# The last norm of a decoder layer: shift folded into the residual, output shared by three engines, small tables loaded only as far as they are read

## The chip, the cores and the metric

The kernel runs on the 8 cores of one Trainium2 chip. Every core computes its own output tokens and reads the whole set of weights from HBM; the cores do not exchange data. The time is device microseconds (us) of the slowest core. The profile is one execution, and the rows shown are those of its slowest core, core 4.

## What is computed

One layer of a hybrid decoder for 256 prompt tokens and 8 sequences of 8 new tokens, in fp32 with D = 2048. A core owns 32 prompt tokens, 2 halo tokens before them and 8 new tokens, 42 columns in all (R = 42). Cut to what matters here:

```
mod = silu(c) @ w_ada + b_ada            # shift, scale, gate, twice
u   = x * (1 + scale1) + shift1
attention A (forgetting, cached pages) and retention B (rotary, decay tables) on u @ w_in
merged = sigmoid(gA) * (oA @ w_pa) + sigmoid(gB) * (oB @ w_pb)
x   = LN(ALPHA * x + gate1 * (merged @ w_o))          # norm 0
h   = gelu(causal_dwconv3(a)) * b,  [a, b] = (x * (1 + scale2) + shift2) @ w_up
y   = LN(ALPHA * x + gate2 * (h @ w_down)) = (v - mean) * rstd * ln2_g + ln2_b   # norm 1, the last
```

## The kernel before

**The weight stream.** All weights stand in HBM in the order in which they are used, as 696 chunks of 128 x 1024 fp32 (512 KB). SyncE (SP) loads them one after the other into 13 buffers (`raw`, RAW = 13), 17 from the merge on; a buffer is loaded again once TensorE has raised `used` for the chunk that was in it (`load`, L503). SP also loads `x` and two tables among the chunks: `consts` (128 x 2341: identity, `eps`, decay, `cross`, rope tables) and `few` (84 x 1302: mask, heads, small sums), both behind chunk RAW + 20 (L515, L516). The nine small loads at the start (b_ada, pages, row_no, ln, w_f, b_f, state, w_conv, s_conv) are issued by GpSimd (POOL) ahead of its memsets, and two gathers of the cached logf follow.

**The order of work.** `schedule()` writes one list of entries; every engine walks it and takes its own. An entry `("chunk", n, ...)` is TensorE work on chunk n; the others follow it by a number of chunks (`at(n + k, ...)`). An `ada`, `q`, `g`, `a` or `b` unit gathers 8 chunks into a PSUM bank of 512 columns. ScalarE (ACT) copies the bank to `row_buf` (`rows_of`, L728), TensorE turns the four 128 x 128 blocks (`turn`, L1240), VectorE (DVE) adds the halves (`use`, L943).

In the middle of the kernel the tile units (`ka`, `va`, `kr`, `vr`) multiply all 266 tokens: ACT and DVE split a chunk into `w_hi` and `w_lo`, and TensorE runs three matmuls for each block.

**The norms.** `o` and `down` are the matmuls ahead of the two norms. Their output is four groups g of 4 blocks x 42 columns (168 columns), in four PSUM banks. Group g is complete after chunks 2g and 2g + 1 of the last unit. For each group: row copy on ACT, turn on TensorE, then on DVE the sum of halves (`added`), times the gate (`gated`, L890), `r = ALPHA * before + gated` (L974), and `r = r - shift` (L890), where the shift is an estimate of the mean from group 0. ACT squares the group (L882), and TensorE sums `r` and `sq` over the partitions by a matmul with `ln_mean` (`norm_sum`). The turn of group 2 stands behind the last chunk, next to the turn of group 3. After the sums DVE makes mean and variance, ACT the square root (L885), DVE the reciprocal (L1113). In the last norm the output of 16 blocks is shared by DVE (blocks 0 to 10) and POOL (blocks 11 to 15): minus mean, times ln2_g, times rstd, plus ln2_b, each step an instruction of its own on each engine. SP stores the two parts (L530) and waits for them.

Of the kernel before, what the change touches and what calls it, by code (L numbers as in the profile page):

```python
# [18 lines left out]
ALU = mybir.AluOpType  # L19
# [13 lines left out]
TS = 8  # L33
# [32 lines left out]
Y_DVE, Y_POOL = slice(0, 11), slice(11, KD)  # L66
# [51 lines left out]
def schedule():  # L118
# [127 lines left out]
def build(nc, a):  # L246
# [137 lines left out]
    with ctx:  # L384
# [37 lines left out]
        added_free = [sem("added_free0"), sem("added_free1")]  # L422
        heads_zero, heads_made, bias_hi_made = sem("heads_zero"), sem("heads_made"), sem("bias_hi_made")
# [59 lines left out]

        def tile_bank(name, h):

            return ACC[TILES.index(name)] if h == 0 else TILE[TILE_NO[name, h] % 2]
# [9 lines left out]
        def _(sp):  # L496
# [35 lines left out]
            sp.wait_ge(out_done, 3 * 16)  # L532

        @block.gpsimd
        def _(pool):
            pool.dma_start(b_ada[:], a["b_ada"]).then_inc(small_in, 16)
            pool.dma_start(pages[:], a["pages"].partition_broadcast(P)).then_inc(idx_in, 16)
            pool.dma_start(row_no[:], a["row_no"]).then_inc(idx_in, 16)
            pool.dma_start(ln[:], a["ln"]).then_inc(late_in, 16)
            pool.dma_start(w_f[:], a["w_f"]).then_inc(late_in, 16)  # L540
            pool.dma_start(b_f[:], a["b_f"].partition_broadcast(P)).then_inc(late_in, 16)
            pool.dma_start(state[:], a["state"]).then_inc(late_in, 16)
            pool.dma_start(w_conv[:], a["w_conv"]).then_inc(late_in, 16)
            pool.dma_start(s_conv[:], a["s_conv"]).then_inc(late_in, 16)
# [9 lines left out]
            pool.wait_ge(idx_made, 1)  # L554
            settle(pool)
            for g in range(NPG):
# [986 lines left out]
```

## Time and profile before

| | us |
|---|---|
| median of 3 runs | 1157.39 |
| the three runs | 1156.52, 1157.39, 1213.85 |
| the profiled execution | 1154.44 |
| its span, slowest core | 1152.0 |
| spans of the 8 cores | 1144.8 to 1152.0 |

| engine | busy us | share of the span |
|---|---|---|
| TensorE (PE) matmul | 945.9 | 82% |
| TensorE weight load (PEld) | 415.9 | 36% |
| VectorE | 184.2 | 16% |
| ScalarE | 184.1 | 16% |
| GpSimd | 135.2 | 12% |

The DMA engines moved 374.32 MB at a mean of 325 GB/s over the span; the chain of work that ended last lies 56% in DMA and 41% in TensorE. The third run of the kernel before stands some 57 us above the other two and is left aside below. The page gives the shape of the whole span; the stretch view gives busy time, granted TensorE clock and GB/s of a window; the timeline gives each instruction with its start.

### The profile page before, as it was taken

Reading aid. Unit: us, or ns where it says so; the run is one execution under the profiler, and the core shown is the slowest. Engines: PE = TensorE matmul, PEld = TensorE weight load, DVE = VectorE, ACT = ScalarE, POOL = GpSimd, SP = SyncE. Lnnn points to the kernel's source line nnn. Section 1 sums busy time; section 2 is a strip of 40 time slices with the busy share of each in tenths; the row PEclk is TensorE's granted clock in tenths of the full one; section 3 lists DMA queues with packets and bytes.
Section 4 is the critical chain, followed back from the end, with each engine's and each line's share of the span. In section 5 each row is a group of like instructions: output and inputs, shape, how many; then the busy total and the mean of one; then the engine's idle time right before and its main releaser. Section 6 shows DMA issues by size and latency. Waiting matters only on the chain.

```text
span 1152.0 us, 12210 instructions; the slowest of 8 cores (1144.8 to 1152.0 us)
## 1 busy us (share of the span) xinstructions
PE 945.9 (82%) x4926; PEld 415.9 (36%) x4926; DVE 184.2 (16%) x370; ACT 184.1 (16%) x359; POOL 135.2 (12%) x275
## 2 busy tenths in 40 slices
PE   5667789999999999999997777777777767776775
PEld 0115186556656656667642112111111111111112
DVE  0001122222323322222231103000000000000003
ACT  0001133322222222332221001100000000000001
POOL 3110230201000010111112001111011101110111
PEclk9888989999999999999999999999999999999899
DMA  9999999999999999999999999999999999999995
GB/s 272 337 331 335 328 329 315 308 336 301 337 323 339 324 337 331 324 342 324 327 340 329 332 334 328 336 331 331 331 336 333 327 332 334 331 325 343 329 328 184
DMA packets 103976, 374.32 MB, mean 325 GB/s; under 512 B 11938, under 2 KB 13518, under 8 KB 103666
## 3 DMA queue, kind: packets, MB, share of 16 engines
q1 hardware_dynamic: 102802, 370.62, 97.4%
q0 software_dynamic: 1120, 2.93, 1.0%
q8 instruction: 39, 0.64, 0.2%
q14 instruction: 15, 0.12, 0.0%
HBM read 371.67 MB, written 1.84 MB: 324 GB/s over the span
## 4 chain that ended last, share of the span: by engine, by line
DMA 56%; PE 41%; DVE 1%; SPq 1%; ACT 1%; issue 0%; POOL 0%; POOLq 0%; DVEq 0%; ACTq 0%
DMA raw<-in_w 56%; PE bank L1131 38%; PE bank L1240 1%; PE bank L1137 1%; SPq L503 1%; DVE w_lo L890 1%; ACT w_hi L728 0%; PE bank L1332 0%; DVE r L890 0%; ACT k_swap L728 0%; SPq L516 0%; SPq L515 0%; POOL r L570 0%; DVE added L943 0%; POOLq L384 0%
## 5 line engine op out<-in xcount | busy, mean ns | idle before, releaser
L1131 PE MATMUL bank<-raw,rows 128*64 128x512 f32 x1152 | 303.6, 626 | 75.5 <-DMA raw<-in_w 73.6
L1131 PE MATMUL bank<-raw,c_silu_of 128*32 128x512 f32 x768 | 162.4, 644 | 45.3 <-DMA raw<-in_w 38.8
L1131 PE MATMUL bank<-u_lo,w_hi 128*128 128x266 f32 x512 | 155.2, 303 | 13.7 <-DVE w_lo L890 13.7
L1131 PEld LDWEIGHTS bank<-raw,rows 128*64 128x64 f32 x1152 | 64.6, 137 | 256.3 <-DMA raw<-in_w 184.1
L1131 PE MATMUL bank<-u_hi,w_lo 128*128 128x266 f32 x512 | 149.7, 292 | 0.0
L1131 PE MATMUL bank<-u_hi,w_hi 128*128 128x266 f32 x512 | 149.5, 292 | 0.0
L728 ACT ACTIVATE row_buf<-bank 128x512 f32<-128x512 f32 x76 | 45.2, 595 | 501.2 <-PE bank L1131 501.2
L1131 PE MATMUL bank<-raw,hidden 128*64 128x512 f32 x352 | 94.7, 618 | 37.0 <-DMA raw<-in_w 36.4
L1131 PEld LDWEIGHTS bank<-u_lo,w_hi 128*128 128x128 f32 x512 | 100.2, 196 | 57.9 <-issue 53.4
L890 DVE TENSOR_TENSOR w_lo<-raw,w_hi 128x1024 fp32r<-128x1024 f32 x64 | 81.2, 1274 | 226.2 <-ACT w_hi L728 226.0
L943 DVE TENSOR_REDUCE added<-bank 128x168 f32<-128x336 f32 x41 | 20.8, 508 | 514.6 <-PE bank L1240 514.6
L1131 PEld LDWEIGHTS bank<-u_hi,w_hi 128*128 128x128 f32 x512 | 100.2, 196 | 0.0
L1131 PEld LDWEIGHTS bank<-u_hi,w_lo 128*128 128x128 f32 x512 | 99.8, 195 | 0.0
L728 ACT ACTIVATE w_hi<-raw 128x1024 fp32r<-128x1024 f32 x64 | 67.4, 1053 | 56.0 <-DMA raw<-in_w 53.3
L1131 PEld LDWEIGHTS bank<-raw,c_silu_of 128*32 128x32 f32 x768 | 25.6, 112 | 127.0 <-DMA raw<-in_w 83.3
L1131 PEld LDWEIGHTS bank<-raw,hidden 128*64 128x64 f32 x352 | 18.1, 136 | 105.6 <-DMA raw<-in_w 85.9
L1131 PE MATMUL bank<-raw,merged 128*64 128x512 f32 x128 | 34.5, 617 | 12.9 <-DMA raw<-in_w 12.7
L1240 PEld LDWEIGHTS bank<-consts,row_buf 128*128 128x128 f32 x260 | 27.7, 141 | 44.9 <-issue 39.4
L1240 PE MATMUL bank<-consts,row_buf 128*128 128x128 f32 x260 | 42.3, 285 | 1.5 <-ACT row_buf L728 1.4
L708 POOL COPY a_ext<-s_conv 128x8 f32<-128x8 f32 x11 | 2.1, 191 | 350.4 <-ACTq L821 350.4
L642 POOL TENSOR_SCALAR probs<-probs,smx 42x522 f32<-42x522 f32 x8 | 12.7, 1592 | 198.1 <-DVE smx L1070 198.1
L585 POOL TENSOR_SCALAR x<-x,mod 128x258 f32<-128x258 f32 (+1 forms) x32 | 14.0, 457 | 80.4 <-DVE mod L890 80.4
(226 smaller groups left out, 505.2 us busy)
## 6 DMA issues: line engine op xcount, KB each, us to landing
raw<-in_w SPq DMA_DIRECT2D x696, 512.0 KB, 18.4
x<-in_x SPq DMA_DIRECT2D x1, 2128.0 KB, 23.2
consts<-in_consts SPq DMA_DIRECT2D x1, 1106.5 KB, 22.5
state<-in_state POOLq DMA_DIRECT2D x1, 512.0 KB, 10.6
out_ret_prompt<-state_p SPq DMA_DIRECT2D x1, 512.0 KB, 14.7
out_ret_sample<-state SPq DMA_DIRECT2D x1, 512.0 KB, 14.4
few<-in_few SPq DMA_DIRECT2D x1, 427.2 KB
out_kv_new<-kv_own SPq DMA_DIRECT2D x1, 336.0 KB, 3.6
```

The lines of the kernel that those rows point to most:

```text
L503: sp.dma_start(raw[SLOT[n]][:], a["w"][n, :, :]).then_inc(landed[SLOT[n]], 16)
L585: nc.gpsimd.tensor_scalar(x[:, k, s:t], x[:, k, s:t], mod[:, KD + k, col:col + 1], mod[:, k, col:col + 1], ALU.mult, ALU.add).then_inc(u_f ...
L642: nc.gpsimd.tensor_scalar(probs[:], probs[:], smx[:, 5:6], None, ALU.mult).then_inc(probs_made, 1)
L708: nc.gpsimd.tensor_copy(a_ext[q][:, :, QP:QP + 2], s_conv[:, k, :]).then_inc(hist, 1)
L728: return nc.scalar.activation(out, in_, ACT.Copy, scale=scale)
L890: return nc.vector.tensor_tensor(out, in0, in1, op)
L943: nc.vector.tensor_reduce(both[:], halves, AX.X, ALU.add).then_inc(turn_is_read(unit), 1)
L1131: return nc.tensor.matmul(out, lhsT, rhs, start=start, stop=stop, skip_group_check=True)
L1137: ins = nc.tensor.transpose(out[0:m, c * P:(c + 1) * P], src[:, c * P:c * P + m], c_("ident"))
L1240: ins = nc.tensor.transpose(TURN[n % 2][:, b * P:(b + 1) * P], block, c_("ident"))
```

## The change

**Tables.** `consts` without its identity is loaded in two pieces that leave out `eps` and `cross`; `few` in two pieces: 42 rows of the mask, and 16 rows of what stands behind it. `eps` and `cross` are written by POOL with memsets instead, 64 of them on a single column.

**Start.** b_ada and the identity are loaded by SP behind chunk 2; POOL does its memsets first and issues its other eight loads once chunk 5 has been used. The gathers of logf stand with those of the pages.

**Norms.** The shift is subtracted from the residual input: one DVE instruction makes `before = ALPHA * before - shift` for groups 1 to 3 (128 x 504), and `r` of these groups is one addition. Only group 0 is still shifted afterwards. The turn of group 2 stands ahead of the last chunk. In the last norm the row copy of group 3 is made in two halves of 256 columns, each of which releases two blocks of the turn.

**The output.** Blocks 0 to 6 are DVE's, 7 to 10 POOL's, 11 to 15 ACT's. DVE subtracts the mean from ACT's blocks and multiplies them by rstd; ACT then makes `* ln2_g + ln2_b` in one ACTIVATE for each block of 42 columns, and stores its part itself.

The core of the diff:

```diff
-Y_DVE, Y_POOL = slice(0, 11), slice(11, KD)
+Y_DVE, Y_POOL, Y_ACT = slice(0, 7), slice(7, 11), slice(11, KD)
@@ schedule
-                at(n + 1 + (g == 2), "turn", kind + "_out", g)
-                at(n + 1 + (g == 2), "use", kind + "_out", g)
+                at(n + 1, "turn", kind + "_out", g)
+                at(n + 1, "use", kind + "_out", g)
...
-                    at(n + 2 + (g == 2), "norm_part", norm, part)
+                    at(n + 2, "norm_part", norm, part)
@@ sync
-                if n == 0:
+                if n == 2:
                     sp.dma_start(c_("ident"), a["consts"][:, 0:P]).then_inc(ident_in, 16)
+                    sp.dma_start(b_ada[:], a["b_ada"]).then_inc(small_in, 16)
...
-                    sp.dma_start(consts[:, P:], a["consts"][:, P:]).then_inc(consts_in, 16)
-                    sp.dma_start(few[:], a["few"]).then_inc(few_in, 16)
+                    cross_at, eps_end = CONST["cross"][0], CONST["eps"][0] + 1
+                    for first, end in ((eps_end, cross_at), (cross_at + H * R, N_CONST)):
+                        sp.dma_start(consts[:, first:end], a["consts"][:, first:end]).then_inc(consts_in, 16)
+                    mask_at, rest_at = FEW["mask"][0], FEW["new_up_to"][0]
+                    for rows_of_few, first, end in ((R, mask_at, rest_at), (2 * H, rest_at, N_FEW)):
+                        sp.dma_start(few[0:rows_of_few, first:end], a["few"][0:rows_of_few, first:end]
+                                     ).then_inc(few_in, 16)
@@ gpsimd
-            pool.dma_start(b_ada[:], a["b_ada"]).then_inc(small_in, 16)
-            pool.dma_start(pages[:], a["pages"].partition_broadcast(P)).then_inc(idx_in, 16)
...
+            nc.gpsimd.memset(c_("eps"), EPS).then_inc(eps_made, 1)
+            nc.gpsimd.memset(cross[:, :, 0:QP], 0.0).then_inc(cross_made, 1)
+            for h in range(H):
+                for t in range(TS):
+                    power = (1.0 - 2.0 ** (-5.0 - h)) ** (t + 1.0)
+                    nc.gpsimd.memset(cross[:, h, QP + t:QP + t + 1], power).then_inc(cross_made, 1)
+            chunk_used(pool, 5)
+            pool.dma_start(pages[:], a["pages"].partition_broadcast(P)).then_inc(idx_in, 16)
...
@@ scalar
-                    copy(row_buf[n % 4][:], src[:]).then_inc(rows_made, 1)
+                    width = COLS // 2 if unit == ("down_out", 3) else COLS
+                    copy(row_buf[n % 4][:, 0:width], src[:, 0:width]).then_inc(rows_made, 1)
+                    if width < COLS:
+                        copy(row_buf[n % 4][:, width:], src[:, width:]).then_inc(last_half_made, 1)
...
+                elif what == "norm_out" and e[1] == 1:
+                    act.wait_ge(y_ready_3, 1)
+                    for k in range(Y_ACT.start, Y_ACT.stop):
+                        nc.scalar.activation(r[:, k, :], r[:, k, :], ACT.Identity, bias=ln[:, 3, k:k + 1],
+                                             scale=ln[:, 2, k:k + 1]).then_inc(y_made_3, 1)
+                    act.wait_ge(y_made_3, KD - Y_ACT.start)
+                    act.dma_start(a["y"][:, Y_ACT, :], r[:, Y_ACT, :]).then_inc(out_done, 16)
@@ vector
+                            dve.wait_ge(base_made, 1 + (kind == "down_out"))
+                            tt(r[:, s, :], before[:, s, :], gated[n % 2][:], ALU.add).then_inc(r_made, 1)
...
+                    nc.vector.scalar_tensor_tensor(out=before[:, GB:, :], in0=before[:, GB:, :], scalar=ALPHA,
+                                                   in1=rep(shift[:], KD - GB), op0=ALU.mult, op1=ALU.subtract
+                                                   ).then_inc(base_made, 1)
...
-                    s = Y_DVE if norm else slice(0, KD)
-                    tt(r[:, s, :], r[:, s, :], rep(mu[:], s.stop), ALU.subtract).then_inc(centered, 1)
+                    for s in ((Y_ACT, Y_DVE) if norm else (slice(0, KD),)):
+                        tt(r[:, s, :], r[:, s, :], rep(mu[:], s.stop - s.start), ALU.subtract).then_inc(centered, 1)
...
+                        tt(y_act, y_act, rep(rstd[:], KD - Y_ACT.start), ALU.mult).then_inc(y_ready_3, 1)
+                        tt(y, y, spread(ln[:, 2, Y_DVE], R), ALU.mult).then_inc(y_scaled, 1)
```

TensorE at the end of the last unit, first of the kernel before. `bank7` holds group 3, `row_buf2` and `row_buf3` the row copies of groups 2 and 3, `raw7` and `raw8` the last two chunks.

```order
L1131 MATMUL bank7<-raw7_56,hidden0_186 64x512 [waits landed7]
L1131 MATMUL bank7<-raw7_56,hidden0_186 64x512
L1131 MATMUL bank7<-raw8_57,hidden0_186 64x512 [waits landed8]
L1131 MATMUL bank7<-raw8_57,hidden0_186 64x512
L1240 MATMUL bank2<-consts_79,row_buf2_111 128x128 [waits ident_in,turn_read0,rows_made]
L1240 MATMUL bank2<-consts_79,row_buf2_111 128x128 x3
L1240 MATMUL bank3<-consts_79,row_buf3_112 128x128 [waits ident_in,turn_read1,rows_made]
L1240 MATMUL bank3<-consts_79,row_buf3_112 128x128 x3
L1131 MATMUL bank4<-r_167,ln_mean_83 128x168 [waits shifted,rows_made,shift_made]
```

And of the changed kernel:

```order
L1174 MATMUL bank7<-raw7_56,hidden0_186 64x512 [waits landed7]
L1174 MATMUL bank7<-raw7_56,hidden0_186 64x512
L1285 MATMUL bank2<-consts_79,row_buf2_111 128x128 [waits ident_in,turn_read0,rows_made]
L1285 MATMUL bank2<-consts_79,row_buf2_111 128x128 x3
L1174 MATMUL bank7<-raw8_57,hidden0_186 64x512 [waits landed8]
L1174 MATMUL bank7<-raw8_57,hidden0_186 64x512
L1285 MATMUL bank3<-consts_79,row_buf3_112 128x128 [waits ident_in,turn_read1,rows_made]
L1285 MATMUL bank3<-consts_79,row_buf3_112 128x128
L1285 MATMUL bank3<-consts_79,row_buf3_112 128x128 [waits last_half_made]
L1285 MATMUL bank3<-consts_79,row_buf3_112 128x128
L1174 MATMUL bank4<-r_167,ln_mean_83 128x168 [waits shifted,rows_made,shift_made]
```

The turn of group 2 now stands between the last two chunks, and the turn of group 3 waits once more, in its middle.

VectorE behind the variance of the last norm, first of the kernel before:

```order
L890 TENSOR_TENSOR rstd_175<-rstd_175,mu_sq_174 128x42 [waits mu_squared,sq_mean_made]
L890 TENSOR_TENSOR r_167<-r_167,mu_173 128x462
L890 TENSOR_TENSOR r_167<-r_167,ln_108 128x462 [waits centered]
L1113 RECIPROCAL rstd_175<-rstd_175 128x42 [waits deviation]
L890 TENSOR_TENSOR r_167<-r_167,rstd_175 128x462 [waits y_scaled,rstd_made]
L890 TENSOR_TENSOR r_167<-r_167,ln_108 128x462 [waits y_mul]
```

And of the changed kernel:

```order
L925 TENSOR_TENSOR rstd_175<-rstd_175,mu_sq_174 128x42 [waits mu_squared,sq_mean_made]
L925 TENSOR_TENSOR r_167<-r_167,mu_173 128x210
L925 TENSOR_TENSOR r_167<-r_167,mu_173 128x294
L1153 RECIPROCAL rstd_175<-rstd_175 128x42 [waits deviation]
L925 TENSOR_TENSOR r_167<-r_167,rstd_175 128x210 [waits centered,rstd_made]
L925 TENSOR_TENSOR r_167<-r_167,ln_108 128x294
L925 TENSOR_TENSOR r_167<-r_167,rstd_175 128x294 [waits y_scaled]
L925 TENSOR_TENSOR r_167<-r_167,ln_108 128x294 [waits y_mul]
```

One large instruction moved from ahead of the reciprocal to behind it (the multiplication by ln2_g), and the two smaller ones on ACT's 210 columns are added.

## Rows read from the trace of the kernel before

**Rows 1.** The page: DMA busy share in 40 slices of the span, in tenths.
```profile
DMA  9999999999999999999999999999999999999995
```

**Rows 2.** Stretches: window, length, PE, PEld, DVE, ACT, POOL busy (count), PEclk, DMA share, GB/s.
```profile
2.00:12.00 10.00, 4.64 (x10) 0.59 (x12) 2.50 (x7) 0.26 (x2) 6.67 (x21) 1.00 0.95 214
...
148.00:154.00 6.00, 5.88 (x26) 5.88 (x27) 3.90 (x4) 2.95 (x4) 3.44 (x4) 0.50 1.00 348
...
200.00:400.00 200.00, 199.68 (x1239) 121.80 (x1237) 57.30 (x103) 54.18 (x110) 19.73 (x30) 1.00 0.99 324
560.00:800.00 240.00, 191.22 (x853) 61.46 (x850) 35.08 (x80) 29.73 (x60) 27.02 (x51) 0.99 1.00 332
```

**Rows 3.** DMA issues in 200 to 300 us: KB each, median us to landing.
```profile
raw<-in_w SPq DMA_DIRECT2D x61, 512.0 KB, 7.4
```

**Rows 4.** The same in 560 to 800 us.
```profile
raw<-in_w SPq DMA_DIRECT2D x155, 512.0 KB, 18.9
```

**Rows 5.** DMA issues of the whole span: KB each, median us to landing.
```profile
consts<-in_consts SPq DMA_DIRECT2D x1, 1106.5 KB, 22.5
...
few<-in_few SPq DMA_DIRECT2D x1, 427.2 KB
...
out_y<-r SPq DMA_DIRECT2D x1, 105.0 KB, 2.5
...
out_lf<-lf SPq DMA_DIRECT2D x1, 12.0 KB, 6.7
```

**Rows 6.** Timeline of TensorE, last 25 us: start us, us, what [idle before it].
```profile
1131.99 0.65 PE L1240 MATMUL bank<-consts,row_buf 128*128 128x128 f32 x4
1132.58 1.08 PE L1131 MATMUL bank<-raw,hidden 128*64 128x512 f32 x4
...
1137.76 1.08 PE L1131 MATMUL bank<-raw,hidden 128*64 128x512 f32 x4
1138.77 1.42 PE L1240 MATMUL bank<-consts,row_buf 128*128 128x128 f32 x8
1140.02 0.45 PE L1131 MATMUL bank<-r,ln_mean 128*128 128x168 f32 x2
...
1142.79 0.55 PE L1131 MATMUL bank<-r,ln_mean 128*128 128x168 f32 x2 [0.66 <-DVE r L890]
```

**Rows 7.** Timeline of ACT, the row copy of group 3.
```profile
1138.88 0.60 ACT L728 ACTIVATE row_buf<-bank 128x512 f32<-128x512 f32 x1 [0.85 <-PE bank L1131]
```

**Rows 8.** Groups of ACT by shape: busy us, mean ns | idle before.
```profile
L728 ACT ACTIVATE vr_rows<-bank 128x256 f32<-128x256 f32 x8 | 3.1, 383 | 18.1 <-PE bank L1137 17.8
...
L885 ACT ACTIVATE rstd<-rstd,consts 128x42 f32<-128x42 f32 x2 | 0.7, 330 | 2.2 <-DVE rstd L890 2.2
```

**Rows 9.** Timeline of DVE: one row of norm 0, then the last norm.
```profile
712.82 0.19 DVE L890 TENSOR_TENSOR mu_sq<-mu 128x42 f32<-128x42 f32 x1
...
1141.06 0.50 DVE L943 TENSOR_REDUCE added<-bank 128x168 f32<-128x336 f32 x1
...
1142.40 0.33 DVE L890 TENSOR_TENSOR r<-r,shift 128x168 f32<-128x168 f32 x1
...
1144.24 0.57 DVE L890 TENSOR_TENSOR mu_sq<-mu 128x42 f32<-128x42 f32 x1
...
1145.34 0.63 DVE L890 TENSOR_TENSOR r<-r,mu 128x462 f32<-128x462 f32 x1
...
1146.56 0.41 DVE L1113 RECIPROCAL rstd<-rstd 128x42 f32<-128x42 f32 x1
...
1147.68 0.90 DVE L890 TENSOR_TENSOR r<-r,ln 128x462 f32<-128x462 f32 x1
```

**Rows 10.** Timeline of POOL: the last memset of the preamble, the last instruction.
```profile
0.36 0.10 POOL L1518 MEMSET const-uint8-127<- 128x1 uint8 x1
...
1148.17 0.81 POOL L570 TENSOR_TENSOR r<-r,ln 128x210 f32<-128x210 f32 x1
```

**Rows 11.** Timeline of SP's queue: the two stores of y, merged.
```profile
1148.61 0.81 SPq L530 DMA_DIRECT2D out_y<-r  x2
```

More of the change, by code:

```diff
@@ L482, in chunk_used, with is_shifted @@
             eng.wait_ge(used, n + 1)
+        def is_shifted(eng, norm, g):
+            if g:
+                eng.wait_ge(r_made, 4 * norm + g + 1)
+            else:
+                eng.wait_ge(shifted, norm + 1)
         def tile_bank(name, h):
@@ L595, in _ @@
                         pool.wait_ge(u_lo_made, 4)
+                        pool.wait_ge(idx_made, 1)
                         settle(pool)
+                        for n in range(NPG):
+                            pool.indirect_dma_start(lf_past[:, n, :], None, a["cache_lf"],
+                                                    bass.IndirectOffsetOnAxis(page_rows[:, n:n + 1], 0)
+                                                    ).then_inc(lf_past_in, 16)
                         for t, name in ((k_past, "cache_k"), (v_past, "cache_v")):
@@ L681, in _ @@
                 elif what == "norm_mean" and e[1] == 1:
-                    y, blocks = r[:, Y_POOL, :], KD - Y_POOL.start
+                    y, blocks = r[:, Y_POOL, :], Y_POOL.stop - Y_POOL.start
                     pool.wait_ge(mu_made, 2)
@@ L688, in _ @@
                 elif what == "norm_scale" and e[1] == 1:
-                    y, blocks = r[:, Y_POOL, :], KD - Y_POOL.start
+                    y, blocks = r[:, Y_POOL, :], Y_POOL.stop - Y_POOL.start
                     pool.wait_ge(rstd_made, 2)
@@ L1086, in _ @@
                     dve.wait_ge(shift_done, e[1] + 1)
+                    before = x1 if e[1] else x_own
                     nc.vector.tensor_scalar(shift[:], NORM_A[:, 256:256 + R], float(KD // GB), None, ALU.mult
                                             ).then_inc(shift_made, 1)
-                elif what == "norm_part":
-                    norm, g = e[1:]
-                    s = slice(GB * g, GB * g + GB)
-                    dve.wait_ge(shift_made, norm + 1)
-                    dve.wait_ge(r_made, 4 * norm + g + 1)
-                    tt(r[:, s, :], r[:, s, :], rep(shift[:], GB), ALU.subtract).then_inc(shifted, 1)
+                    dve.wait_ge(shift_made, e[1] + 1)
+                    nc.vector.scalar_tensor_tensor(out=before[:, GB:, :], in0=before[:, GB:, :], scalar=ALPHA,
+                                                   in1=rep(shift[:], KD - GB), op0=ALU.mult, op1=ALU.subtract
+                                                   ).then_inc(base_made, 1)
+                elif what == "norm_part" and e[2] == 0:
+                    dve.wait_ge(shift_made, e[1] + 1)
+                    tt(r[:, 0:GB, :], r[:, 0:GB, :], rep(shift[:], GB), ALU.subtract).then_inc(shifted, 1)
                 elif what == "norm_mean":
@@ L1235, in turn @@
                 for b in range(GB):
+                    if unit == ("down_out", 3) and b == GB // 2:
+                        pe.wait_ge(last_half_made, 1)
                     block = src[:, b * P:(b + 1) * P]
@@ L1363, in _ @@
                         pe.wait_ge(rows_made, ROWS_NO[NORM_OF[norm], 1] + 1)
-                    for bank, src, made in ((NORM_A, r, shifted), (NORM_B, sq, squared)):
-                        pe.wait_ge(made, 4 * norm + g + 1)
+                    is_shifted(pe, norm, g)
+                    for bank, src in ((NORM_A, r), (NORM_B, sq)):
+                        if src is sq:
+                            pe.wait_ge(squared, 4 * norm + g + 1)
                         ins = mm(bank[:, 0:GB * R], ln_mean[:],
```

60 lines of the change are left out of this document (31 added, 29 removed).

## The prediction

> **What bounds the kernel now.** I read the page first. The DMA row of the 40 slices [rows 1] is at 9 in every slice but the last: what sets the time is how many bytes are moved, plus what lies ahead of the first transfer and behind the last chunk. The stretch view [rows 2] says how far this holds. From 560 to 800 us the DMA share is 1.00 at 332 GB/s while TensorE is busy 191 of 240 us, so TensorE waits. From 200 to 400 us TensorE is busy 199.68 of 200 us, and the rate falls to 324 GB/s: here the tile units bound, and the transfers keep pace. The time from issue to landing shows the same from the other side: 18.9 us at 560 to 800 us, where the queue is full [rows 4], and 7.4 us at 200 to 300 us, where chunks lie ready before they are used [rows 3]. Then the end: the timelines of TensorE [rows 6], ACT [rows 7], DVE [rows 9], POOL [rows 10] and SP [rows 11] give a chain in which nothing is hidden by a transfer any more. From the start of the last chunk's matmuls at 1137.76 to the first store at 1148.61 it is 10.85 us long.
>
> **A. The tables.** The second piece of `consts` is 1106.5 KB and `few` 427.2 KB [rows 5]. The new pieces are, by their shapes, 128 x (1312 + 564) x 4 B = 938.0 KB and (42 x 522 + 16 x 690) x 4 B = 128.8 KB, so 466.9 KB or 0.478 MB less. The transfers stand in a stretch that is bound by DMA; at 332 GB/s [rows 2] that is **1.44 us**. It is kept through the tile units, since they begin when their first chunk arrives, and all that follows moves up with them. If it were lost there, it would be worth 0; that is the lower end, 1.44 the upper. The 64 memsets on one column and two others, at 0.10 us [rows 10], cost POOL at most 6.6 us, and it has nothing else to do before its next wait, which is for chunk 5. Their cover is the whole start; if it were gone, the loads behind them would be late by these 6.6 us.
>
> **B. The start.** The same bytes go later, and the first chunks land earlier. From 2 to 12 us the engines are 0.95 busy and yet move 214 GB/s [rows 2], since small pieces of 32 to 512 bytes are mixed with the chunks. Moved behind chunk 5, they take the same time there. I take **0**. If the low rate came from the start itself, and deferring recovered it, up to (332 - 214) x 10 us = 1.18 MB or 3.6 us would be gained; if the later places cost more, the loss is bounded by the same number in the other direction, since it is all that these pieces cost now. I keep small parts of both for the range. The two logf gathers move to the place of the page gathers, ahead of POOL's next work; nothing on TensorE waits for them within several chunks, so 0.
>
> By the Trainium skill, "DMA: Bandwidth & Descriptors", section "Queues, rings and completion order", each DMA engine takes packets from its queues in turn. By that rule small pieces on another queue hold back the chunks beside them wherever they stand, and the sum is unchanged, which is also what I take.
>
> **C. From the last chunk to the sums.** This is worked on core 4; a turn costs TensorE 1132.58 - 1131.99 = 0.59 us [rows 6]. Now it stands between the last two chunks, where nothing covers it: the last chunk begins at 1138.35 instead of 1137.76, and the row copy that starts at 1138.88 [rows 7] starts at 1139.47. Against that, the copy of 512 columns takes 0.60 us and one of 256 columns 0.38 [rows 7, 8], so the first two blocks can be turned 0.22 us earlier, and the second half is ready at about 1140.2. The turn of group 3 before ended at 1138.77 + 1.42 = 1140.19 [rows 6], 0.7 us after its copy; with two blocks left behind the second half, 0.45 us, it ends at about 1140.6. On the old path DVE was still busy with group 2 and took up group 3 at 1141.06 [rows 9]. Now group 2 is done by then, so DVE starts at 1140.6: 0.45 us earlier, in spite of the turn in front. Then one instruction of 0.33 us with its gap, 0.44 us together, falls away (the shift at 1142.40 [rows 9]). Group 3 is ready about 0.87 us earlier than at 1142.73, at 1141.86.
>
> But TensorE is late next. Its six sums of groups 0 to 2 started at 1140.02 [rows 6] at a pitch of 0.29 us; they now start behind the later turn, at 1140.5, and end at 1142.2. So group 3's sums begin at 1142.2 instead of 1142.79, and run without a gap. I take **0.7 us** gained; the ends are 0.3 (the turn is late by one more wait) and 0.9 (all of DVE's gain). The added instruction of 504 columns on DVE, by the slope between 168 columns (0.33) and 462 (0.63) [rows 9] about 0.68 us, stands ahead of group 1 and in a gap of DVE; it delays group 1 by 0.4 us, and groups 2 and 3 not at all. In norm 0 the same edits stand under the chunk loads: 0, and if that cover were gone they would still gain. Later the ACT table for the square root loads in DVE's time, as before.
>
> **D. The output.** Here the change adds DVE work behind the reciprocal. Before it: the variance, then 462 columns minus the mean, 462 times ln2_g. Now 210 and 294 columns minus the mean, 0.38 + 0.46 us by the slope, instead of 0.63 + 0.64: the reciprocal comes about 0.3 us earlier. Behind it: before, two instructions of 462 columns, of which the last took 0.90 instead of 0.63 [rows 9]. Now 210, 294, 294 and 294 columns, 0.38 + 3 x 0.46 = 1.76 us and four gaps of 0.03, and again something on top for POOL. What that something is, the rows show: `mu_sq` takes 0.19 us in norm 0, where POOL is idle, and 0.57 in the last norm, where POOL works [rows 9]. So DVE needs 1.9 to 2.4 us behind the reciprocal instead of 1.6. SP issues DVE's store first and POOL's behind it, 0.4 us each [rows 11], so POOL's 168 columns instead of 210 bring nothing: the second issue follows DVE's end. In sum a gain of 0.3 + 0.1 (POOL's first instructions are shorter, and the variance waits less) against a loss of 0.3 to 0.8. I take **-0.2 us**, with ends of +0.1 and -0.4.
>
> ACT gets its 210 columns 0.4 us behind the reciprocal. An ACTIVATE of 42 columns with a bias read from memory took 0.33 us [rows 8]; five in a pipeline are 1.3 to 1.7 us, so its store is issued 1.8 to 2.1 us behind the reciprocal, ahead of SP's second. ACT's queue has issued nothing before, so no row shows its landing; the nearest are a store of y at 2.5 us and the store of lf at 6.7 us behind others [rows 5]. I take 2.5, the same tensor at the same place, and keep 6.7 for a rival.
>
> Two rules of the Trainium skill stand beside this. "GPSIMD Engine Reference", section "Specifications", says that GpSimd and VectorE share their way into SBUF and contend when VectorE reads two inputs there. By that rule alone the four DVE instructions would each meet POOL, and D would be -0.4 rather than -0.2. "DMA: Bandwidth & Descriptors", section "Issuing engines are not separate DMA queues", says that an issue on a second engine saves only the issuing time; by that, ACT's store is worth one issue of SP and no bandwidth.
>
> **Sum.** 1.44 + 0 + 0.7 - 0.2 = 1.9 us. The profiled execution, 1154.44 us (span 1152.0 and 2.4 around it), becomes 1152.5. The runs shown lie higher: 1156.52 and the median of 1157.39. The middle of the three executions that agree is 1156.5, so I forecast **1154.6 us**.
>
> **The rivals.**
>
> *The bytes are hidden.* The tile units bound for more than 200 us [rows 2], with chunks ready ahead of use [rows 3]; if the start of that stage is set by something else than its first chunk, A is worth 0. Then only C and D are left, 0.5 us: 1156.0. Against it: ahead of the stage the transfers are full as well. 0.15.
>
> *The start gains more.* If the low rate of the first 10 us [rows 2] is recovered in good part by chunks alone, up to 3.6 us come on top: 1151.0 at the far end, 1152.8 at half. 0.12.
>
> *TensorE's clock.* From 148 to 154 us, at the beginning of the tile units and after a stretch in which it waited for chunks, TensorE is granted 0.50 of its clock [rows 2], the lower of its two levels, at which a matmul takes twice as long. With chunks at other moments this stretch can vanish (3 us gained, 1151.6) or be as long again (3 us lost, 1157.6). 0.08 each.
>
> *Slower: ACT's store is last.* If the first transfer on a queue that was idle lands as late as the store of lf, 6.7 us [rows 5], it lands at about 1.9 + 6.7 = 8.6 us behind the reciprocal, while SP's second store is there at 2.6 + 2.5 = 5.1. The end moves by 3.5 us: 1154.6 + 3.5 = 1158.1, slower than before. It decides from a landing of 3.2 us on, and turns the sign from about 5.1. For it: no row of that queue. Against it: the DMA engines are empty then. 0.07.
>
> My own case has 0.50. **How the numbers follow:** that case with its bounds and the spread of the runs reaches from 1152 to 1157. Taking in the hidden bytes, half of the start, and most of the slower rival, I give 1150.5 to 1158.5 for 8 in 10. All of it lies within 2% (23 us), which is about what a measurement of this kernel can tell from no change. So faster by over 2%: 0.02; within 2%: 0.96; slower by over 2%: 0.02. For no change or slower within this I hold some 0.2.
>
> **What would show it.** In the changed profile: `few` and `consts` in four loads of together 1067 KB, and each core's last chunk earlier by about 1.4 us; the matmuls of the last chunk directly behind a turn; the `added` of group 3 about 1.2 us behind the end of the last chunk (1141.06 - 1138.84 = 2.2 before); no gap on TensorE ahead of group 3's sums; the reciprocal earlier and DVE's last instruction about 2 us behind it; ACT's store issued before SP's second. A first store from ACT that lands later than 3.2 us, a last chunk that is not earlier, or a tile stage with another stretch of low clock would make the prediction wrong.

## The result and the profile after

In the first comparison the changed kernel took 1174.68 us and the kernel before 1175.47 us, both medians of 11 runs. In more than half of these runs one die was slower, whatever the kernel; the comparisons leave such runs out, and so do all means below, which also leave out the cores of such a die in a profile, and any run that stands over 6 us above the fastest of its kernel. What is left is 1153.3 us for the change (4 runs) and 1157.4 us for before (5 runs), a ratio of 0.9962 (0.9948 to 0.9976): 4.1 us faster. Four comparisons give 4.1, 3.6, 3.7 and 3.8 us. The forecast was a gain of 1.9 us. By a limit of 2% this is no change; but the interval of the ratio lies wholly below 1, so it is a gain, and it is twice the one that was worked out.

The rows of the change are those of core 4 (span 1147.9 us; its slowest core, core 1, has 1151.9) of the same kernel run as an experiment, `e0_whole`. The kernel before took between 1153.5 and 1165.2 us from one comparison to the next, so absolute times of one profile are not set against those of another; stretches of a few us are.

The stretch view, with the columns of [rows 2]:

```profile
2.00:12.00 10.00, 4.27 (x12) 0.59 (x12) 2.79 (x6) 0.27 (x2) 2.90 (x70) 1.00 0.97 266
...
148.00:154.00 6.00, 6.00 (x41) 6.00 (x41) 3.34 (x4) 3.27 (x5) 2.17 (x5) 0.78 1.00 339
200.00:400.00 200.00, 199.67 (x1243) 121.77 (x1242) 56.36 (x102) 53.35 (x109) 19.75 (x30) 1.00 1.00 327
560.00:800.00 240.00, 188.25 (x841) 58.33 (x840) 34.10 (x78) 29.97 (x62) 26.20 (x52) 1.00 1.00 331
```

The first stretch moves 266 GB/s instead of 214, at nearly the same busy share. This is given back soon after: as a mean of the eight cores the change moves 252 GB/s instead of 208 from 2 to 12 us, but 301 instead of 304 from 2 to 42 us. The two long stretches are as they were: still one bound by DMA, one by TensorE. From 148 to 154 us the granted clock is 0.78 instead of 0.50, but the stretch from the first to the last tile is not shorter (421.2 us here, 420.6 before, from ACT's first and last `w_hi` of the tiles).

DMA issues, KB each and median us to landing, against [rows 5]:

```profile
consts<-in_consts SPq DMA_DIRECT2D x1, 656.0 KB, 17.4
...
consts<-in_consts SPq DMA_DIRECT2D x1, 282.0 KB, 19.4
out_y<-r SPq DMA_DIRECT2D x1, 147.0 KB, 2.1
out_y<-r ACTq DMA_DIRECT2D x1, 105.0 KB, 1.9
...
few<-in_few SPq DMA_DIRECT2D x1, 85.6 KB
out_y<-r SPq DMA_DIRECT2D x1, 84.0 KB, 2.1
...
few<-in_few SPq DMA_DIRECT2D x1, 43.1 KB
```

The four table loads (656.0, 282.0, 85.6 and 43.1 KB) are 1066.7 KB together, as said. ACT's store lands in 1.9 us.

The timelines of the tail, in the order TensorE, ACT, DVE, POOL and SP, against [rows 6, 7, 9 to 11]:

```profile
1134.86 0.66 PE L1285 MATMUL bank<-consts,row_buf 128*128 128x128 f32 x4
1135.45 1.08 PE L1174 MATMUL bank<-raw,hidden 128*64 128x512 f32 x4
1137.01 0.72 PE L1285 MATMUL bank<-consts,row_buf 128*128 128x128 f32 x4 [0.48 <-ACT row_buf L751]
1137.57 0.45 PE L1174 MATMUL bank<-r,ln_mean 128*128 128x168 f32 x2
...
1139.28 0.45 PE L1174 MATMUL bank<-r,ln_mean 128*128 128x168 f32 x2
```

```profile
1136.58 0.66 ACT L751 ACTIVATE row_buf<-bank 128x256 f32<-128x256 f32 x2 [1.01 <-PE bank L1174]
...
1143.02 1.68 ACT L917 ACTIVATE r<-r,ln 128x42 f32<-128x42 f32 x5 [1.07 <-DVE r L925]
1144.72 0.41 ACTq L920 DMA_DIRECT2D out_y<-r  x1
```

```profile
1132.64 0.20 DVE L1129 TENSOR_SCALAR shift<-bank 128x42 f32<-128x42 f32 x1 [1.27 <-PE bank L1174]
1132.88 0.68 DVE L1132 SCALAR_TENSOR_TENSOR x<-x,shift 128x504 f32<-128x504 f32 x1
...
1137.77 0.51 DVE L975 TENSOR_REDUCE added<-bank 128x168 f32<-128x336 f32 x1 [0.97 <-PE bank L1285]
1138.31 0.33 DVE L925 TENSOR_TENSOR gated<-added,gate 128x168 f32<-128x168 f32 x1
1138.67 0.34 DVE L925 TENSOR_TENSOR r<-x,gated 128x168 f32<-128x168 f32 x1
1140.05 0.33 DVE L937 TENSOR_REDUCE mu<-bank 128x42 f32<-128x168 f32 x1 [1.04 <-PE bank L1174]
...
1140.54 0.50 DVE L925 TENSOR_TENSOR mu_sq<-mu 128x42 f32<-128x42 f32 x1
...
1142.17 0.40 DVE L1153 RECIPROCAL rstd<-rstd 128x42 f32<-128x42 f32 x1
1142.60 0.38 DVE L925 TENSOR_TENSOR r<-r,rstd 128x210 f32<-128x210 f32 x1
1142.90 0.77 DVE L925 TENSOR_TENSOR r<-r,ln 128x294 f32<-128x294 f32 x1
1143.70 0.61 DVE L925 TENSOR_TENSOR r<-r,rstd 128x294 f32<-128x294 f32 x1
1144.35 0.47 DVE L925 TENSOR_TENSOR r<-r,ln 128x294 f32<-128x294 f32 x1
```

```profile
1143.42 0.57 POOL L588 TENSOR_TENSOR r<-r,ln 128x168 f32<-128x168 f32 x1
```

```profile
1144.85 0.81 SPq L546 DMA_DIRECT2D out_y<-r  x2
```

And two rows of DVE of the kernel before, which give the marks for a measure of the tail that needs no common clock:

```profile
1135.45 0.20 DVE L1087 TENSOR_SCALAR shift<-bank 128x42 f32<-128x42 f32 x1 [1.04 <-PE bank L1131]
...
1143.75 0.33 DVE L902 TENSOR_REDUCE mu<-bank 128x42 f32<-128x168 f32 x1 [1.02 <-PE bank L1131]
```

From `shift` to `mu` it is 8.30 us before and 7.41 after: 0.89 us gained. From `mu` to the first store of SP it is 1148.61 - 1143.75 = 4.86 before and 1144.85 - 1140.05 = 4.80 after: nothing gained by the output on three engines. On this core the rest of the 4 us is not in the tail.

### The profile page after: what moved, and what is told of

Read it like the earlier page. It is cut to its first block, busy times and chain, and to the rows that moved or that the text cites. A ratio compares the mean times of both kernels' runs of the same rounds, so it can differ in the third digit from the quotient of the medians.

```text
span 1173.0 us, 12284 instructions; the slowest of 8 cores (1146.6 to 1173.0 us)
## 1 busy us (share of the span) xinstructions
PE 957.6 (82%) x4926; PEld 419.1 (36%) x4926; DVE 181.6 (15%) x368; ACT 185.9 (16%) x365; POOL 136.3 (12%) x340
## 4 chain that ended last, share of the span: by engine, by line
DMA 56%; PE 41%; DVE 1%; ACT 1%; SPq 1%; issue 0%; ACTq 0%; DVEq 0%
DMA raw<-in_w 56%; PE bank L1174 38%; PE bank L1285 2%; PE bank L1180 1%; DVE w_lo L925 1%; ACT w_hi L751 1%; SPq L513 1%; DVE r L925 0%; PE bank L1377 0%; ACT k_swap L751 0%; SPq L520 0%; SPq L519 0%; DVE rstd L925 0%; DVE mu_sq L925 0%; ACT row_buf L751 0%
## 5 line engine op out<-in xcount | busy, mean ns | idle before, releaser
L1174 PE MATMUL bank<-raw,rows 128*64 128x512 f32 x1152 | 310.4, 634 | 77.5 <-DMA raw<-in_w 75.9
L751 ACT ACTIVATE row_buf<-bank 128x512 f32<-128x512 f32 (+1 forms) x77 | 45.3, 590 | 505.3 <-PE bank L1174 505.3
## 6 DMA issues: line engine op xcount, KB each, us to landing
consts<-in_consts SPq DMA_DIRECT2D x1, 656.0 KB, 16.6
consts<-in_consts SPq DMA_DIRECT2D x1, 282.0 KB, 19.4
```

Of the source, the lines that this page charges most:

```text
L751: return nc.scalar.activation(out, in_, ACT.Copy, scale=scale)
L1174: return nc.tensor.matmul(out, lhsT, rhs, start=start, stop=stop, skip_group_check=True)
```

## The experiments

Each kernel below is the kernel before with some of the change's edits (or all), measured beside the kernel before on the same chip. "-2.3 ± 0.5" is the difference of the means in us, with its standard error. The ratio and its interval hold the outlying runs too. For the norm edits, the gathers, the whole without its start and the added loads of `few` that interval reaches beyond 1: there the difference of the means is clear only because such runs are left out.

### Which part brings what

The whole change; only the order in which some semaphores are named differs:

> The changed kernel once more, beside the kernel before on the same chip. The first comparison gave 0.35 to 0.4% (about 4 us) where the prediction's terms gave 1.9 us. Theory 1 (the terms are right but for the last norm, which is worth 1.1 us by the two traces): 2.5 us faster, ratio 0.9978. Theory 2 (one of the parts is worth some 1.5 us more than its term): ratio 0.996 again.

Measured -3.6 ± 0.4, ratio 0.9970 (0.9959 to 0.9981).

The tables alone, four loads and the memsets:

```diff
-sp.dma_start(consts[:, P:], ...); sp.dma_start(few[:], ...)
+two pieces of consts, few[0:R, mask] and few[0:2*H, rest]; memsets of eps and cross
```

> The kernel before with the tables alone: consts and few loaded in four pieces without what is not read, eps and cross by memsets. Theory 1 (bytes at the full rate): 467 KB less, 1.4 us faster, ratio 0.9988. Rival (the old few on 84 rows and the long rows of consts cost more than their bytes): 3 us faster, ratio 0.9974. Rival (hidden by the tile units): 0.

Measured -2.3 ± 0.5, ratio 0.9979 (0.9970 to 0.9989). More than the 1.44 of the bytes, though the error reaches down to near it.

The start alone:

```diff
-pool: b_ada, eight loads, two logf gathers, ahead of or behind the memsets
+sp: ident and b_ada behind chunk 2; pool: memsets, wait for chunk 5, eight loads; gathers with those of the pages
```

> The kernel before with the start alone: b_ada and the identity behind chunk 2, the other small loads of GpSimd behind chunk 5, the logf gathers with the page gathers. Theory 1 (the same bytes later): 0, ratio 1.000. Rival (the start is where the missing gain lies): 1.5 us or more faster, ratio 0.9987 or less.

Measured -1.3 ± 0.3, ratio 0.9989 (0.9979 to 1.0000). Again, on another chip:

> The start alone once more (the same kernel as the one that gave 0.9989, interval 0.9979 to 1.0), to halve the uncertainty. Theory 1 (only the same bytes later; up to 140 us the profiles show 0.1 MB more moved, 0.3 us): ratio 0.9997. Rival (the start is worth more than a microsecond): ratio 0.9989 again.

Measured -1.9 ± 0.4, ratio 0.9984 (0.9970 to 0.9997). So a term that was forecast at 0 is worth some 1.5 us when it is the only change. The whole without it:

> The whole change without its start: tables and norm edits alone. The whole gave 0.997 and 0.9962 (3.5 to 4.2 us). Theory 1 (start worth 0.3 us): 3.2 us or more faster, ratio 0.9972. Rival (start worth 1.3 us): 2.4 us faster, ratio 0.998.

Measured -3.5 ± 0.7 from three runs; two more stand at 1164.6 and 1165.2, so that the ratio is 1.0021 (0.9971 to 1.0071). As a time it tells little of the start. But its profile (of the run at 1164.6 us, whose loss comes later) shows when the tile units begin, by the first `w_hi` that ACT makes of their chunks. Core 4 of the kernel before, of this kernel and of the whole:

```profile
145.75 1.06 ACT L728 ACTIVATE w_hi<-raw 128x1024 fp32r<-128x1024 f32 x1 [3.96 <-DMA raw<-in_w]
143.29 1.06 ACT L750 ACTIVATE w_hi<-raw 128x1024 fp32r<-128x1024 f32 x1 [3.64 <-DMA raw<-in_w]
143.46 1.06 ACT L751 ACTIVATE w_hi<-raw 128x1024 fp32r<-128x1024 f32 x1 [4.33 <-DMA raw<-in_w]
```

As a mean of the cores this is at 145.1 us before, at 143.6 with the tables alone, at 144.9 and 143.7 with the start alone, at 142.9 here, and at 142.9 to 143.5 in the four profiles of the whole. So the tables bring the tile units forward by some 2 us, and the start edits on top of them bring nothing that these profiles show.

The norms and the output together, then the norm edits without the output, then the output alone:

```diff
-at(n + 1 + (g == 2), "turn", ...); r = ALPHA * before + gated, then r - shift
+at(n + 1, "turn", ...); before = ALPHA * before - shift, then r = before + gated; row copy of group 3 in halves
```

> The kernel before with the norm edits alone: shift in the residual, turn of group 2 between the last chunks, row copy in halves, y on three engines. Theory 1 (from the landmarks of the two traces: 0.9 us up to the mean, 0.1 behind it, 0.2 in the store): 1.1 us faster, ratio 0.999. The prediction's own terms: 0.5 us, ratio 0.9996. Rival (something is gained in norm 0 too, or ahead of the last chunk): 2.5 us or more.

Measured -1.2 ± 0.3 (one of eleven runs, at 1170.2, widens the ratio to 1.0001, 0.9978 to 1.0024).

> The norm edits up to the mean alone: shift in the residual, turn of group 2 between the last chunks, row copy in halves; y as before on two engines. Theory 1 (the stretch from the shift to the mean is 0.90 us shorter in every profile with these edits): 0.9 us faster, ratio 0.9992, and that stretch at 7.4 us. The prediction's own term: 0.7 us.

Measured -1.5 ± 0.4 (ratio 1.0015, 0.9971 to 1.0058, with one run at 1167.9). In its profile `shift` to `mu` is 7.40 to 7.45 us on all eight cores, as in every kernel with these edits but for a core here and there, against 8.1 to 9.3 without them.

> y on three engines alone; the rest as before. The prediction's own term: 0.2 us slower, ratio 1.0002. Rival (from the landmarks of the two first traces): 0.3 us faster. In the profile the stretch from the mean to the end, 7.6 to 8.25 us before, tells them apart.

Measured -0.3 ± 0.4, ratio 0.9997 (0.9984 to 1.0010): no difference.

### Why the tables bring more than their bytes

The table `few` has 84 rows, `consts` 128. Two kernels add four loads of the same size to the kernel before, 1.75 MB, and let ACT wait for them ahead of the first tile. The first loads all of `few` four more times:

```diff
+for t in extras: sp.dma_start(t[:], a["few"])                  # 84 x 1302, 427.2 KB
```

> The kernel before with the whole old table few (84 x 1302, 427.2 KB) loaded four more times, 1.75 MB, into buffers that are free then; ACT waits for these loads ahead of the first tile. The tables measured 2.25 us against 1.44 forecast from bytes. Theory bytes (a table costs its bytes at 332 GB/s, and the 0.8 us is spread between comparisons): +5.3 us, ratio 1.0045. Theory shape (rows of 84 partitions keep fewer of the 16 engines at work, so few costs more than its bytes): over +6 us, up to +8, ratio 1.0052 to 1.007. A loss under 4 us would say that the bytes are hidden in part.

Measured +7.6 ± 0.4, ratio 1.0040 (0.9996 to 1.0083).

```diff
+for t in extras: sp.dma_start(t[:], a["consts"][:, P:P + 854])   # 128 x 854, 427.0 KB
```

> The control of the other kernel: the same number of bytes in four extra loads of 128 x 854 instead of 84 x 1302, same buffers and wait. By both theories the bytes at 332 GB/s: +5.3 us, ratio 1.0045. Shape theory wants it faster than the 84-row kernel by 1 to 3 us; bytes theory wants the two equal within 0.5 us.

Measured +5.2 ± 0.4, ratio 1.0061 (1.0022 to 1.0099; the ratios are wider than the means because each holds runs that the means leave out). The control costs its bytes, 5.2 for 5.3. The four loads of 84 rows cost 2.4 ± 0.45 us more, 0.6 for each load. The order rests on the outlying runs being left out: without that, the ratios of the two kernels are not told apart. And the two differ not only in rows: a row of `few` is 5208 bytes long, one of the control 3416, and they come from two tables; which of these costs the time was not tested. The profiles show where. GB/s in 40 slices of 1.25 us from 60 to 110 us, core 4, of the kernel before:

```profile
GB/s 324 315 338 324 306 318 324 343 270 240 256 227 292 380 375 410 413 406 390 351 318 318 328 321 380 347 331 315 344 315 351 315 370 298 354 324 351 357 295 357
```

Of the kernel with the tables alone:

```profile
GB/s 347 328 341 315 305 349 335 303 310 328 306 329 305 321 324 324 308 305 331 351 334 328 351 370 367 311 341 295 298 318 328 318 374 390 298 354 360 344 298 360
```

Of the control, with the pieces of `consts` loaded four more times beside the one old `few`:

```profile
GB/s 288 311 302 324 328 318 318 388 346 301 249 208 276 301 367 358 383 340 336 327 363 318 328 292 305 341 354 351 367 347 354 357 341 252 357 311 338 338 318 298
```

Of the kernel with `few` loaded four more times, and its stretch from 72 to 84 us:

```profile
GB/s 344 351 347 302 322 300 325 256 343 238 205 226 200 207 207 212 198 222 247 237 332 287 347 366 370 410 387 380 311 308 295 305 315 305 344 321 328 370 279 331
```

```profile
72.00:84.00 12.00, 4.02 (x12) 1.06 (x12) 1.14 (x3) 1.09 (x1) 3.96 (x10) 0.59 1.02 214
```

With `few` loaded five times the DMA engines are busy all the time and move 198 to 247 GB/s for eleven slices. Before, the dip is some four slices long (240, 256, 227 the lowest); the control has one of about the same length and none like it behind it, and the kernel with the tables alone has none. So the dip belongs to the old `few`. How much of it is lost is another matter. Before, it is caught up: the twelve slices from 270 to 351 have a mean of 334 GB/s. With `few` five times it is not: the twenty slices from 343 to 380 have a mean of 281.

The Trainium skill, "DMA: Bandwidth & Descriptors", section "Why a DMA increments its semaphore by 16 and not by 1", says that a transfer runs on as many engines, up to 16, as divide its slowest dimension. By that rule 84 rows run on 14 engines, and four loads would cost 16/14 of 5.3 us, an estimate of 6.1. The measured 7.6 ± 0.4 is above it, and the 214 GB/s at a busy share of 1.02 do not look like two idle engines. By these numbers the rule alone is not the whole of it; what the rest is stays open.

### Which part of the start

Only the two gathers moved:

```diff
-pool, at the start: wait idx_made; two indirect loads of lf_past
+pool, ahead of the page gathers: the same two
```

> Only the two gathers of the cached logf move to the place of the page gathers (with VectorE's one instruction that makes their row numbers); the small loads and b_ada stay at the start. The start edits together measured 1.3 and 1.9 us faster in two comparisons. Theory L, it is the small loads that hold the first chunks back and the gathers have no part: 0 us, ratio 1.0000 (0.3 us either way). Theory G, it is the gathers, row-wise transfers whose software work stands at the start: -1.0 to -1.6 us, ratio 0.9986 to 0.9991.

Measured -1.6 ± 0.5, ratio 0.9991 (0.9947 to 1.0035).

> The kernel that moves only the two logf gathers, a second time and on another chip if there is one. The first comparison had six runs at 1162.5 to 1164.8 us against eighteen of before at a mean of 1165.2, 1.6 us faster, but its interval was wide (0.9947 to 1.0035). Theory G, the gathers at the start cost what the start edits bring: again -1.0 to -1.8 us, ratio 0.9985 to 0.9991. Theory N, the first comparison was chance, since the packets of the software queue take no less time with the gathers moved (11.5 us before 260 us against 10.5): 0 us, ratio within 0.9997 to 1.0003.

Measured -0.8 ± 0.5, ratio 1.0016 (0.9985 to 1.0048, with two runs at 1166). Together -1.2 ± 0.35.

The gathers and the eight loads, without b_ada and the identity:

> The start edits without the move of b_ada and of the identity: POOL issues its memsets first and its eight other loads behind chunk 5, the logf gathers stand with those of the pages; b_ada is still POOL's first issue and the identity stands behind chunk 0. Theory L, the eight small loads count: nearly all of the 1.3 to 1.9 us, -1.2 us or more, ratio 0.9990 or less. Theory B, it is the place of b_ada and the identity, by which chunks 1 and 2 come earlier: not over 0.4 us faster, ratio 0.9997 or more. Either way the bytes moved by 140 us should be within 0.1 MB of the kernel before, as with all the start edits.

Measured -2.0 ± 0.3, ratio 0.9971 (0.9946 to 0.9996): as much as the start edits with them. So the place of b_ada and the identity brings nothing that these comparisons can show.

Only the six loads that are needed late (ln to s_conv, 744 KB) behind chunk 5:

> Only the six small loads that nothing needs for 100 us (ln, w_f, b_f, state, w_conv, s_conv, 744 KB) go behind chunk 5; b_ada, the two index loads and the gathers stay at the start. Theory L, pieces that are mixed with the first chunks cost time that they don't cost later: -1.0 us or more, ratio 0.9991 or less. Theory G: 0 to -0.4 us, ratio 0.9997 to 1.0.

Measured -1.5 ± 0.45, ratio 0.9984 (0.9972 to 0.9996). Beside it the kernel with the gathers alone ran on the same chip. From 2 to 12, to 22, to 32 and to 42 us, core 4, first the gathers alone:

```profile
2.00:12.00 10.00, 3.95 (x10) 0.55 (x12) 2.05 (x6) 0.26 (x2) 6.05 (x20) 1.00 0.96 198
12.00:22.00 10.00, 4.90 (x14) 0.56 (x12) 0.00 (x0) 0.00 (x0) 0.00 (x0) 0.56 0.98 337
22.00:32.00 10.00, 7.97 (x32) 1.33 (x28) 0.36 (x2) 0.60 (x1) 0.00 (x0) 0.93 1.00 318
32.00:42.00 10.00, 4.29 (x18) 0.58 (x16) 0.00 (x0) 0.60 (x1) 0.00 (x0) 0.93 0.99 329
```

Then the six loads moved:

```profile
2.00:12.00 10.00, 4.92 (x12) 0.59 (x12) 1.26 (x7) 0.26 (x2) 3.35 (x15) 1.00 0.95 259
12.00:22.00 10.00, 6.78 (x24) 1.00 (x24) 0.00 (x0) 0.60 (x1) 4.83 (x8) 0.95 1.03 318
22.00:32.00 10.00, 6.20 (x24) 1.04 (x20) 0.36 (x2) 0.00 (x0) 0.00 (x0) 0.84 1.01 331
32.00:42.00 10.00, 4.21 (x16) 0.52 (x12) 0.00 (x0) 0.60 (x1) 0.51 (x1) 0.67 0.99 336
```

The first 10 us gain 61 GB/s and the next 10 give 19 back; over the 40 us the sum is 0.62 MB on this core. Over all eight cores the view says less: 304.6 against 308.1 GB/s from 2 to 42 us (0.14 MB), and 322.9 against 325.5 from 2 to 140 us, which is 0.36 MB or 1.1 us. The packets of the software queue, which carries these loads, took a mean of 10.9 us of the 16 engines up to 260 us with the gathers alone, 9.9 with the six loads moved, 10.5 before. For the six loads this goes the way of the 1.5 us, but it does not prove it: the two profiles of the start edits, which are of one and the same kernel, have 323.1 and 325.0 GB/s from 2 to 140 us, and the kernel before has 322.6. For the gathers the profile shows no gain at all: their queue takes longer, if anything. That the six loads cost less behind chunk 5 rests on the times; where the time goes, for them as for the gathers, stays open.

### With and without the output on three engines

```diff
+tables, start and norm edits
 y on VectorE and GpSimd, as before
```

> The whole change without the output on three engines: tables, start and norm edits, y shared by VectorE and GpSimd as before. From the parts, -2.25 (tables), -1.3 to -1.9 (start), -1.45 (sums): -4.5 to -5.6 us if they add up. Theory cost, the output on three engines loses 0.2 to 0.3 us (from the mean of the eight cores, 8.17 us against 7.90 from mu to the end): this kernel is 0.2 to 0.3 us faster than the whole change, ratio about 0.996. Theory gain, the three engines bring the 0.3 us that their own comparison showed: it is 0.3 us slower than the whole.

Measured -4.8 ± 0.4, ratio 0.9955 (0.9941 to 0.9968).

> The whole change again, beside its version without the three engines, on the same chip: 3.5 to 4.1 us faster than before, ratio 0.9965 (0.9955 to 0.9975), and by theory cost 0.2 to 0.3 us slower than the version without the three engines.

Measured -3.7 ± 0.7, ratio 0.9968 (0.9954 to 0.9983). Both again on another chip:

> The change without the output on three engines, once more, beside the whole. Its first run was 4.8 us faster than before, 1.1 us (0.7 either way) faster than the whole. Theory cost, three engines at the output lose time (the term of -0.2, with -0.4 as its end): again faster than the whole, by 0.3 us or more, ratio to before about 0.996. Theory none, the output is worth nothing either way and the 1.1 us was chance: equal to the whole within 0.3 us.

Measured -4.3 ± 0.4, ratio 0.9955 (0.9930 to 0.9981).

> The whole change a third time, for the comparison with its version without the three engines. 3.5 to 3.7 us faster than before in the two comparisons so far, so ratio 0.997 (0.9960 to 0.9980). Theory cost: slower than the version without the three engines by 0.3 us or more. Theory none: equal within 0.3 us.

Measured -3.8 ± 0.4, ratio 0.9956 (0.9931 to 0.9981). The two comparisons put the version without the three engines 1.1 ± 0.7 and 0.5 ± 0.5 us ahead, 0.7 ± 0.4 together; the output alone had shown 0.3 ± 0.4 the other way. From `mu` to the end of a core it takes a mean of 7.90 and 7.97 us without and 7.90 and 7.94 us with them in these profiles; in two earlier ones with the three engines, `e0_whole` and `e3_norms`, it takes 8.17. So the profiles show no gain, and the times don't settle the sign. The version without is faster than the kernel before, and nothing here shows it slower than the whole.

## Why the prediction was off by half

**What bounds the kernel** held in the main: chunks that arrive earlier bring the tile units forward, and the tail can be read apart from them. That the parts add up did not hold. Measured alone the parts are -2.3 (tables), -1.5 (start, both comparisons), -1.5 (norm edits) and -0.3 (output), which is 5.6 for a whole of 3.8; the excess is about twice its error. Tables and norm edits add up to 3.8 without the rest, the whole without the start took -3.5 ± 0.7, and the tile units begin no earlier with the start edits than without them. So the gain of the start may be one that the tables bring as well. That is a reading, and the three runs without the start are too few to show it.

**A. The tables: a term that was mis-sized.** "At 332 GB/s that is 1.44 us" took one price for every byte. The bytes are right, the price of `few` is not. By the two added-load kernels an old `few` costs 7.6 / 4 = 1.9 us, and what `consts` saves (168.5 KB, 0.17 MB) at the control's 5.2 us for 1.75 MB 0.5 us. The new `few`, 128.8 KB, is 0.4 us at the control's price and 0.6 at the old `few`'s. That makes 1.8 to 2.0 us, against a measured 2.3 ± 0.5. It takes the four added loads to cost the same each, and the one in the kernel before to cost as much as they do; the latter is not shown, as its dip is caught up on core 4. The slices of 1.25 us of the kernel before would have given a warning; I had read the rate from a stretch of full chunks [rows 2] and not from the stretch in which the tables are loaded.

**B. The start: the step that failed.** "Moved behind chunk 5, they take the same time there. I take 0." Made alone, the move is not free of effect: 1.3 and 1.9 us were gained, and 1.5 with the six late loads alone. It is the only term whose measured size lies off its forecast by more than twice its error. The rule of equal turns for all queues that I set beside it asks for 0, and the times of these kernels are against it. The mechanism of the rival is not borne out either. The rate of the first 10 us did rise, from 208 to 252 GB/s over the eight cores, but by 42 us nothing of it is left (304 and 301), so the gain is not the 3.6 us of that bound, or a share of it. That the rival at half of the bound, 1152.8 us, came nearest to what was measured is luck. What the start edits save, and whether they save it in the whole change too, stays open.

**C. The sums: right in mechanism, near in size.** The last chunk stands directly behind the turn of group 2; `added` of group 3 begins 1137.77 - 1136.53 = 1.24 us behind the end of the last chunk, where 1.2 was said; the 504 columns take 0.68 us, as estimated; TensorE runs without a gap into group 3's sums at 1139.28. From the start of the turn of group 2 these are 4.42 us away; forecast, from the same place, were 1142.2 - 1137.76 = 4.44, and before it was 5.03. That is 0.6 of the 0.89 (the working itself gave 1142.79 - 1142.2 = 0.59, and 0.7 was taken); 0.1 lies ahead of it and 0.2 between the sums and `mu`, 0.96 before [rows 6] and 0.77 now, which the forecast did not have. From `mu` to the end of a core the kernels with the norm edits take a mean of 7.90 us, those without 7.74 (7.63 to 7.90 from one kernel to the next), so that some 0.7 may be left. The times say 1.5 ± 0.4 and, with the output, 1.2 ± 0.3; whether norm 0 adds to it the profiles can't tell.

**D. The output: mis-sized by its 0.2, at 0.** The reciprocal comes earlier by more than said: 2.12 us behind `mu` instead of 2.81, 0.7 where 0.4 was taken. Part of this was a slip in the working: 0.38 + 0.46 against 0.63 + 0.64 is 0.43, not 0.3. DVE's last instruction ends 2.25 us behind the reciprocal's end instead of 1.61 us, 0.6 later, as said. The sum is nil. The 294 columns take 0.77 and 0.61 us while POOL works and 0.47 when it has stopped. The Trainium skill, "GPSIMD Engine Reference", section "Specifications", says that GpSimd and VectorE share their way into SBUF and contend when VectorE reads two inputs there; in these three instructions the trace agrees. But not every instruction beside POOL pays: the 210 columns times rstd, begun at 1142.60, 0.05 us ahead of POOL's own, take 0.38 us, which is what the slope gives without POOL. So "the four DVE instructions would each meet POOL" was too many.

**The rivals.** The bytes are not hidden: the tables count. The granted clock at the head of the tile units went up from 0.50 to 0.78 on core 4, from 148 to 154 us, without making its tile stage shorter, so the price of that rival was not borne out there. On core 1 it went the other way: 1.00 and 0.56 in the two stretches of 3 us from 147 us before, 0.50 and 0.50 with the change. ACT's store landed in 1.9 us, far from the 3.2 at which it would have been last, and was issued before SP's second, as said. The sign "each core's last chunk earlier by about 1.4 us" could not be read, since one profile differs from the next by more than that.

**The range** reached down to 1150.5 with half of the start's bound in it, and the 1153.3 us of the first comparison lies in it; the median of all its runs, 1174.68, does not. The 1154.6 us stood on a base of 1156.5, where the kernel before had 1157.4 in the comparison; with that base the same sum would have said 1155.5. So 0.9 us of the nearness of the forecast is luck. What failed for sure is the sum: 1.9 us lies below the interval of the first comparison (2.8 to 6.0 us). It is short in A (1.44 for 2.3 ± 0.5) and perhaps in C (0.7 for 1.5 ± 0.4 by the times, 0.7 to 0.9 by the rows), and in B it puts at nothing what brings 1.5 us alone.

## What to carry to other kernels

In a kernel that is bound by transfers, the bytes of a removed load give its price only roughly: here one more load of a table of 84 rows cost 1.9 us where its bytes said 1.3. Look at the GB/s in fine slices of the very stretch in which it is moved, and add them up well past that stretch: a dip can be caught up behind it, and 44 GB/s more in the first 10 us can be given back in the next 30. A term that is put at nothing because "the same bytes move" deserves a run of its own. And measure parts together as well as alone: four gains that add up to 5.6 us made 3.8. For an output of 10 us at the end, measure between two marks on one engine: the 0.9 us shows there on nearly every core, while the times of whole runs have an error of 0.3 to 0.5 us.

## What the runs showed of the hardware

- With loads of 84 x 1302 fp32 (427.2 KB each) in a row the DMA engines move 198 to 247 GB/s, busy throughout (share 1.02 from 72 to 84 us); with loads of 128 x 854 from another table most slices stay at 300 and above. The difference is 0.6 us for each load, by means that leave out outlying runs.
- Six small loads, 744 KB in pieces from 4 to 512 KB, cost 1.5 ± 0.45 us less behind the sixth chunk of 512 KB than beside the first, when nothing else is changed; the GB/s of the profiles do not show it clearly.
- The kernel's only store from ACT's queue (105 KB) lands in 1.9 us, about as SP's (2.1).
- POOL and VectorE side by side: 128 x 294 on VectorE takes 0.61 to 0.77 us instead of 0.47; 128 x 210, begun just ahead of POOL's instruction, takes its 0.38.
